# Moving modulation vectors from a state-space scan to the stages behind it

**Trace summary.** The page is one execution under the profiler, slowest core; times in us unless marked ns, Lnnn a source line. Parts: engine busy times, 40 slices in busy tenths (PEclk is TensorE's granted clock), DMA queues, the critical chain, the costliest instruction groups (busy, mean ns, idle before and its releaser), DMA issues.

```text
span 3208.9 us, 55948 instructions
## 1 busy us (share of the span) xinstructions
PE 3125.6 (97%) x23706; PEld 2877.1 (90%) x23706; DVE 1772.8 (55%) x2719; ACT 472.4 (15%) x928; POOL 292.8 (9%) x153
## 2 busy tenths in 40 slices
PE   6899999989999999999999999999999999999999
PEld 3788888878889988898888888899999999999999
DVE  6447844544145355575636854677665565565443
ACT  2104510000001233411310012220000000000000
POOL 0003410000000555320000000000010000000000
PEclk8999999999999999999999999999999999999999
DMA  9874467767574433343344442424544444444443
GB/s 408 338 296 159 187 251 307 291 259 278 209 292 155 149 115 116 122 158 140 123 170 158 158 144 95 141 103 159 186 164 175 160 180 157 172 168 170 159 165 135
DMA packets 51026, 599.51 MB, mean 187 GB/s; under 512 B 9535, under 2 KB 12190, under 8 KB 13342
## 3 DMA queue, kind: packets, MB, share of 16 engines
q1 hardware_dynamic: 50846, 596.88, 48.4%
HBM read 593.70 MB, written 3.16 MB: 186 GB/s over the span
## 4 chain that ended last, share of the span: by engine, by line
PE 92%; DMA 3%; DVE 3%; DVEq 1%; ACT 1%; issue 0%; POOLq 0%; SPq 0%; POOL 0%; ACTq 0%
PE bank L2658 25%; PE bank L787 21%; PE bank L280 17%; PE bank L736 11%; PE bank L310 4%; DMA ring<-in_t_mod 3%; PE bank L733 2%; PE bank L322 2%; PE bank L561 1%; PE aux L1653 1%; PE bank L388 1%; PE bank L551 1%; PE aux L1700 1%; PE aux L1232 1%; PE bank L1250 1%; DMA ring<-in_t_glu 0%
## 5 line engine op out<-in xcount | busy, mean ns | idle before, releaser
L787 PE MATMUL bank<-hT,ring 128*128 128x128 f32 x3776 | 457.9, 276 | 1.0 <-POOLq L1638 1.0
L787 PEld LDWEIGHTS bank<-hT,ring 128*128 128x128 f32 x3776 | 438.6, 192 | 15.4 <-issue 13.7
L2658 PE MATMUL bank<-arena,ring 128*128 128x128 f32 x3440 | 396.4, 275 | 0.0
L2658 PEld LDWEIGHTS bank<-arena,ring 128*128 128x128 f32 x3440 | 390.2, 192 | 0.0
L280 PE MATMUL bank<-arena,ring 128*128 128x256 f32 x1536 | 339.9, 384 | 8.2 <-DVE arena L636 5.5
L280 PEld LDWEIGHTS bank<-arena,ring 128*128 128x128 f32 x1536 | 294.5, 192 | 49.8 <-issue 6.0
L736 PE MATMUL bank<-hT,ring 128*128 128x256 f32 x1472 | 321.8, 380 | 0.0
L736 PEld LDWEIGHTS bank<-hT,ring 128*128 128x128 f32 x1472 | 278.5, 190 | 39.5 <-issue 2.5
L280 PE MATMUL bank<-hT,ring 128*128 128x256 f32 x1024 | 225.3, 382 | 4.5 <-DVE hT L994 4.5
L280 PEld LDWEIGHTS bank<-hT,ring 128*128 128x128 f32 x1024 | 195.4, 192 | 31.7 <-issue 4.5
L787 PE MATMUL bank<-arena,ring 128*128 128x128 f32 x1728 | 207.9, 275 | 1.5 <-DVEq L601 1.5
(11 more groups left out here) (447 smaller groups left out, 3982.1 us busy)
## 6 DMA issues: line engine op xcount, KB each, us to landing
ring<-in_t_mod SPq DMA_DIRECT2D x64, 2048.0 KB, 13.3
ring<-in_t_gu SPq DMA_DIRECT2D x44, 2048.0 KB, 7.5
ring<-in_t_out SPq DMA_DIRECT2D x16, 2048.0 KB, 7.5
ring<-in_t_zs SPq DMA_DIRECT2D x16, 2048.0 KB, 7.6
ring<-in_t_down SPq DMA_DIRECT2D x16, 2048.0 KB, 7.3
ring<-in_t_gdn SPq DMA_DIRECT2D x12, 2048.0 KB, 7.5
ring<-in_t_u SPq DMA_DIRECT2D x8, 2048.0 KB, 9.7
ring<-in_t_z SPq DMA_DIRECT2D x8, 2048.0 KB, 9.4
```

Source lines behind the costliest of these rows:

```text
L787: last = nc.tensor.matmul(out[:, P * at:P * at + P], a[:, j, :], tile_at(b, j), start=j == 0 and q in (0, 3), stop=j == half - 1 and q in ...
L2658: last = nc.tensor.matmul(out[:, P * q:P * q + P], a[:, j, :], b[:, j, :], start=begins and q == 0 and j == 0, stop=ends and q == len(grou ...
```

**Old kernel.**

- time, median of 3: 3212.27 us
- span of the profiled execution: 3208.9 us
- TensorE busy: 3125.6 us (97%)
- VectorE busy: 1772.8 us (55%)
- ScalarE, GpSimd busy: 472.4 us (15%), 292.8 us (9%)
- mean DMA rate: 187 GB/s
- mean granted clock of TensorE: 0.991
- chain that ended last: TensorE 92%, DMA 3%, VectorE 3%

**Computes.**

```python
c_act = jax.nn.silu(c)
for layer in range(DEPTH):                       # DEPTH = 2, N_A = 1
    if layer == N_A:
        kv_shift, kv_scale = jnp.split(c_act @ kv_mod_w + kv_mod_b, 2, axis=-1)
        h_kv = modulate(rmsnorm(x, kv_norm_g), kv_shift, kv_scale)
        shared = nsa_shared_kv(h_kv, w_kv, ...)
    shift, scale, gate = jnp.split(c_act @ mod_w[layer] + mod_b[layer], 3, axis=-1)
    h = modulate(rmsnorm(x, norm_g[layer]), shift, scale)     # h * (1 + scale) + shift
    out = s5_mixer(h, ...) if layer < N_A else nsa_mixer(h, ..., *shared)
    x = x + gate[:, None, :] * out
return rmsnorm(x, final_norm_g)
```

**Change tried.** The scan's rows go, and with them ScalarE's copies and the bias step. Each vector that a later stage needs is formed one stage later than before: `glu` forms KSH, `out` KSC, and the key stage both SH1 and SC1, in eight pairs. The ring's order in the key stage becomes dense, pair, dense, pair, dense, in four turns over the twelve dense slots of `kv` and `kvrow`. The scan's dense slots lie one behind the other and write to two banks in turn.

```diff
-ORDER = [("mod0", 16), ("u", 16), ("z", 16), ("glu", 16), ("out", 16), ("kv", 16), ("kvrow", 4),
+ORDER = [("mod0", 16), ("u", 16), ("z", 8), ("glu", 16), ("out", 16), ("kv", 24), ("kvrow", 4),
          ("cmp", 2), ("q", 16)]
-MIXED = ("u", "z", "glu", "out", "kv", "q")
+MIXED = ("u", "glu", "out", "q")
-PAIRS = {"mod0": 0} | {n: 8 + 4 * k for k, n in enumerate(MIXED)}
-ROWS = ("mod0", "z")
+PAIRS = {"mod0": 0, "u": 8, "glu": 12, "out": 16, "kv": 20, "q": 28}
+PAIR_COUNT = {"u": 4, "glu": 4, "out": 4, "kv": 8, "q": 4}
+KV_DENSE, KV_PAIR = (0, 3, 6), (1, 4)
+KV_COLUMNS = {2: (0,), 3: (1,), 5: (2,), 6: (3,), 8: (4,), 9: (5,), 11: (6, 7)}
...
+        def stream_kv(sp, mod_src):
+            kv, rows = tiles_of("kv"), tiles_of("kvrow")
+            for turn in range(4):
+                for x in range(3):
+                    m = 3 * turn + x
+                    load(sp, *place("kv", m // 4, m % 4), kv(0, m) if m < 8 else rows(0, m - 8))
+                    if x < 2:
+                        p = 2 * turn + x
+                        for (n, r), y in sorted(zip(mod_slots("kv", p // 2, p % 2), range(2))):
+                            load(sp, n, r, mod_src(0, 2 * (PAIRS["kv"] + p) + y))
...
+        def kv_columns(pe, m):
+            for p in KV_COLUMNS.get(m, ()):
+                mod_columns(pe, "kv", p // 2, p % 2)
...
         def act_ssm(act):
...
                     nc.scalar.copy(z_all[:, 2 * m:2 * m + 2, :],
-                                   bank[s][:].rearrange("p (f n) -> p f n", f=2)).then_inc(slot_free[s], 1)
-                    act.wait_ge(rows_ready_m, COUNT["mod0"] + m + 1)
-                    act.wait_ge(cols_ready, COUNT["mod0"] + m)
-                    nc.scalar.copy(rstd[:], z_rows[:, 0:SLOT_COLS]).then_inc(slot_free[row % RING], 1)
+                                   z_bank[m % 2][:].rearrange("p (f n) -> p f n", f=2)).then_inc(slot_free[s], 1)
...
         def pe_ssm(pe):
...
                 if b % 2 == 0:
                     slot_ready(pe, "z", i, k)
-                dense_piece(n % RING, hT, KD * (b % 2), KD)
-                if b % 2 == 0:
                     if m:
-                        old, old_turn = row_place(m - 1)
-                        wait_free(pe, old + RING, old_turn)
-                        mod_row_columns(rstd[:], z_rows[:, 256 + 2 * m - 2:256 + 2 * m])
-                    wait_landed(pe, row, turn)
-                    wait_free(pe, row, turn)
-                    mod_rows(row, z_rows[:, 0:SLOT_COLS])
+                        wait_free(pe, n + 2, r)
+                dense_piece(n % RING, z_bank[m % 2], hT, KD * (b % 2), KD)
...
         def dve_norm1(dve):
             dve_rstd(dve, 1)
             dve_modulated(dve, tiles(B(0)), col("kv_norm_g"), KSC, KSH)
-            dve_mods(dve, "kv")
+            for p in range(PAIR_COUNT["kv"]):
+                if p == 6:
+                    dve_cmp_in(dve)
+                mod_pair(dve, "kv", p // 2, p % 2)
+            dve_mod_bias(dve, "kv")
             dve_modulated(dve, hT[:], col("norm_g", 16, 16), SC1, SH1)
```

More of the change, by code:

```diff
@@ L81 @@
 COUNT = dict(ORDER)
-MIXED = ("u", "z", "glu", "out", "kv", "q")
-DENSE = {n: 0 if n == "mod0" else c // 2 if n in MIXED else c for n, c in ORDER}
+MIXED = ("u", "glu", "out", "q")
+DENSE = {n: 0 if n == "mod0" else 8 if n == "kv" else c // 2 if n in MIXED else c for n, c in ORDER}
 PBASE = {n: sum(DENSE[m] for m, _ in ORDER[:k]) for k, (n, _) in enumerate(ORDER)}
-PAIRS = {"mod0": 0} | {n: 8 + 4 * k for k, n in enumerate(MIXED)}
-ROWS = ("mod0", "z")
+PAIRS = {"mod0": 0, "u": 8, "glu": 12, "out": 16, "kv": 20, "q": 28}
+PAIR_COUNT = {"u": 4, "glu": 4, "out": 4, "kv": 8, "q": 4}
+KV_DENSE, KV_PAIR = (0, 3, 6), (1, 4)
+KV_COLUMNS = {2: (0,), 3: (1,), 5: (2,), 6: (3,), 8: (4,), 9: (5,), 11: (6, 7)}
 LATE = [("zc", 8), ("zs", 16), ("o", 8), ("gdn", 12), ("za", 4), ("qb", 4), ("kb", 4), ("vb", 4),
@@ L105 @@
 ACT_BASE = {n: sum(len(SPLIT[m]) for m in ACTED[:k]) for k, n in enumerate(ACTED)}
-TURNS = {n: 4 * k for k, n in enumerate(m for m in MIXED if m not in ROWS)}
+TURNS = {n: sum(list(PAIR_COUNT.values())[:k]) for k, n in enumerate(PAIR_COUNT)}
 def build(nc, t):
@@ L244, in steps @@
             count = DENSE[name] if count is None else count
+            if name == "kv":
+                for m in range(count):
+                    body(m // 4, m % 4)
+                return
             if count // 4 > 1:
@@ L255, in place @@
         def place(name, i, k):
+            if name in ("kv", "kvrow"):
+                m = 4 * i + k + (DENSE["kv"] if name == "kvrow" else 0)
+                return BASE["kv"] + 7 * (m // 3) + KV_DENSE[m % 3], 0
             return (BASE[name] + 4 * (k // 2) + 3 * (k % 2), 2 * i) if name in MIXED else (BASE[name] + k, i)
         def mod_slots(name, i, k):
+            if name == "kv":
+                first = BASE["kv"] + 7 * i + KV_PAIR[k]
+                return [(first + (1 - x if first % RING == RING - 1 else x), 0) for x in range(2)]
             return [(BASE[name] + 4 * k + (2 - x if name == "q" else 1 + x), 2 * i) for x in range(2)]
@@ L289, in dense @@
                 body(m // 4, m % 4)
-                if m % 2 == 0 and m:
+                if name == "kv":
+                    kv_columns(pe, m)
+                elif m % 2 == 0 and m:
                     mod_columns(pe, name, (m // 2 - 1) // 2, (m // 2 - 1) % 2)
-            mod_columns(pe, name, (pairs - 1) // 2, (pairs - 1) % 2)
+            if name != "kv":
+                mod_columns(pe, name, (pairs - 1) // 2, (pairs - 1) % 2)
+        def kv_columns(pe, m):
+            for p in KV_COLUMNS.get(m, ()):
+                mod_columns(pe, "kv", p // 2, p % 2)
         def dense_slot(pe, name, i, k, act, ready=None):
@@ L303, in dense_slot, with dense_piece @@
             last.then_inc(products, 1)
-        def dense_piece(s, act, first, count):
+        def dense_piece(s, out, act, first, count):
             w = ring[:, s, :].rearrange("p (j n) -> p j n", n=SLOT_COLS)
@@ L309, in dense_piece @@
                 f, j = m // KD, m % KD
-                last = nc.tensor.matmul(bank[s][:, T * f:T * f + T], w[:, j, P * f:P * f + P], act[:, j, :],
+                last = nc.tensor.matmul(out[:, T * f:T * f + T], w[:, j, P * f:P * f + P], act[:, j, :],
                                         start=j == 0, stop=j == KD - 1)
@@ L324, in body @@
                 last.then_inc(products, 1)
+                kv_columns(pe, DENSE["kv"] + k)
             steps(pe, name, body)
-        ACC = {n: (B(1, 0, 1024) if n == "q" else E[:, 0:1024] if n == "u" else E[:, 1024:2048])
+        ACC = {n: (B(1, 0, 1024) if n == "q" else B(2, 0, 1024) if n == "kv" else E[:, 0:1024] if n == "u" else E[:, 1024:2048])
                .rearrange("p (b x n) -> p b x n", b=2, x=2) for n in TURNS}
@@ L376, in dve_mod_bias @@
         def dve_mod_bias(dve, name):
-            dve.wait_ge(acc_used, TURNS[name] + 6)
+            n = 4 * PAIR_COUNT[name]
+            dve.wait_ge(acc_used, TURNS[name] + PAIR_COUNT[name] + 2)
             at = 4 * PAIRS[name]
-            nc.vector.tensor_tensor(mod[:, at:at + 16], A(MOD_BANK[name], 0, 16), col("mod_b", at, 16), ALU.add)
+            nc.vector.tensor_tensor(mod[:, at:at + n], A(MOD_BANK[name], 0, n), col("mod_b", at, n), ALU.add)
             dve.drain()
@@ L412, in body @@
                 s = product_ready(act, name, i, k)
-                at = slice(2 * k, 2 * k + 2) if isinstance(i, int) else ds(8 * i + 2 * k, 2)
+                at = slice(8 * i + 2 * k, 8 * i + 2 * k + 2) if isinstance(i, int) else ds(8 * i + 2 * k, 2)
                 nc.scalar.activation(dst[:, at, :], bank[s][:].rearrange("p (f n) -> p f n", f=2), func,
@@ L418, in wait_drained @@
         def wait_drained(eng, name):
-            n = BASE[name] + COUNT[name] - 1
+            n = place("kv", 1, 3)[0] if name == "kv" else BASE[name] + COUNT[name] - 1
             eng.wait_ge(slot_free[n % RING], n // RING + 2)
@@ L1191, in z_place @@
             n, r = place("z", i, k)
[L1192 to L1198, removed]
+            return i, k, n, r, m
+        z_bank = [bank[0], bank[3]]
         def act_ssm(act):
@@ L1210, in act_ssm @@
                 if b % 2:
-                    i, k, n, m, row, turn = z_place(b)
+                    i, k, n, r, m = z_place(b)
                     s = product_ready(act, "z", i, k)
                     nc.scalar.copy(z_all[:, 2 * m:2 * m + 2, :],
-                                   bank[s][:].rearrange("p (f n) -> p f n", f=2)).then_inc(slot_free[s], 1)
-                    act.wait_ge(rows_ready_m, COUNT["mod0"] + m + 1)
-                    act.wait_ge(cols_ready, COUNT["mod0"] + m)
-                    nc.scalar.copy(rstd[:], z_rows[:, 0:SLOT_COLS]).then_inc(slot_free[row % RING], 1)
+                                   z_bank[m % 2][:].rearrange("p (f n) -> p f n", f=2)).then_inc(slot_free[s], 1)
             finish(SBLOCKS - 1)
@@ L1263, in pe_ssm @@
                     inputs(b + 1)
```

(26 more changed lines are left out.)

**Estimate beforehand.** The prediction took TensorE, never pausing, to bound the scan, and the pairs' landing plus VectorE's work the key stage. Terms -15 + 27 = +12 us, taken as 10 us, gave 3222 us, range 3204 to 3238.

**After the run.** Change in run time: +0.8%.

The kernel became slower: 3240.11 us, the median of 5 executions, against 3211.0 us of the kernel before; the ratio of the executions counted is 1.008 with a 95% interval of 1.0068 to 1.0092. One of the five, 9265.27 us at a mean granted clock of 0.62, is left out of the ratio. The other four lie on two levels: 3224.42 us, and 3239.56, 3240.11 and 3240.58 us. The profiled execution took 3239.56 us (span 3237.4 us) and so shows the upper level.

The account below looks back on a forecast made before the run.

Parts of the forecast that it names:

- The scan gives about 15 us: Scan: removing eight modulation rows and their columns saves TensorE 17.6 us, of which about 15 us come back as gain.
- the 0.2 us a step: Scan: hand-over between VectorE, ScalarE and GpSimd makes the steps stop about 0.2 us short of TensorE's pace.
- Four more column groups, 3.2 us: Key stage: eight modulation pairs replace four, so TensorE pays four more column groups, 4 x 0.79 = 3.2 us.
- The ring loses about 27 us: Key stage: pairs load only after the previous pair leaves; seven more at about 25.5 us end about 27 us later, columns included.
- The way to the other side: Key stage: pairs land in under 8 us through in-order queueing; it loses only 5 us, time 3202 us; faster given 0.14.

**Why the prediction was right and where it was not.**

The change made the kernel some 29 us slower, 3240.11 against 3211.0 us. The main cause is that in the key stage, whose ring now has the order dense, pair, dense, pair, dense in four turns, the third dense tile of each turn comes late. TensorE waits for it 16.2 us in all, and the dense slots behind these waits run partly at the lower clock and take another 8.5 us. The tile stands behind both tiles of a pair. The three are issued within 5 us and can be used 17.3 to 18.7 us after the first of these issues, while TensorE has one dense slot of 13.9 us to fill the time. Two limits hold it back at once: the DMA engines, which are 98% to 100% busy while the three land, and VectorE, which must leave the pair before. Halving VectorE's sums over the pairs took away only 1.1 us of the waits. With the sums halved and this one tile moved ahead of its pair, at the same bytes, all waits were gone and the kernel took 3198 us in six of ten executions, in place of 3222. What the new order brings with the sums in full was not run.

The second cause comes only in some executions, three of the four counted ones: `cmp`, the stage behind, takes 26.5 us in place of 14.4, because two groups of one-column products now stand right ahead of it. With them moved away this level was not seen in five executions. Put ahead of `cmp` in the kernel before, eight such products raised four of six executions by 16 to 18 us.

- **Direction and size: slower was right, the size too small: 3222 us forecast, with 3204 to 3238 as the range.** The median is 2 us above the range's end; the one execution without the slow `cmp` took 3224.42 us. In the trace the scan and `glu` give 17.1 us, where 15 were forecast, and the key stage up to `cmp` loses 29.2, where 27 were forecast. The sum stayed too small because it has no term for `cmp`, 13.2 us, and the some 3 us behind it.
- **The scan gives about 15 us: nearly right.** With the key stage left as before, the kernel took 3192.43 us against 3209.58, 17.2 us less. The steps themselves gave 10.8 us, the scan with its end 11.8, since the hand-over from engine to engine costs more than the 0.2 us a step that I took (two steps need 21.73 us, of which TensorE waits 0.64 and 0.08). I missed the rest: `glu` no longer waits 2.2 us for its tile, and two slots take 27.73 us there where, behind that wait, they took 30.89.
- **Four more column groups, 3.2 us: right in size, wrong in effect.** 0.79 us each, as before. But that two of them stand directly ahead of `cmp` costs some 16 us in three of the four counted executions, the distance of the two levels, which no step of the prediction had.
- **The ring loses about 27 us because a pair's turn-round is landing plus VectorE's 13 us: the loop is there, but it is not the only limit.** The chain of waits of the change does run through this loop, and a pair takes 24.2 us where 25.5 were forecast. The step that failed was that VectorE's part of it sets TensorE's pace: with VectorE's work on the pairs halved, 15.1 of the 16.2 us of waits stayed, and VectorE's sums were gone from the chain. What is left is how much must land between the moment a slot comes free and the moment TensorE has used up what it holds: three tiles in one dense slot's time. Halving the pairs' bytes, with VectorE at full length, left 0.6 us of waits, which fits both limits, since it shortens the loop as well. That the 27 us came so near is in part luck. The last pair ended about 9 us earlier than forecast (836.7 us, and 17.1 us gained before it, against 863). But the stage does not end with its last pair, as I took it to: the last dense slot ends 9 us after it. And 8.5 us of the loss are the clock's, which the forecast did not have.
- **The way to the other side, pairs that land in under 8 us: not met,** but it named a right term. With the pairs' loads halved three of ten executions took 3198.78 to 3200.58 us.
- **The clock: left out of the sum.** In the slots behind the waits the granted clock was 0.71 to 0.83 over ten-microsecond slices, and 0.52 through `cmp`, against 1.00 all through these dense slots and `cmp` before. The Trainium skill, on the page "TensorE: Matmul & The Clock Gate", Part 1, says that the default state is the throttled one and that activity releases it; for the slots behind the waits this trace agrees, 15.58 to 17.08 us against 14.06.

The Trainium skill also says, on the page "DMA: Bandwidth & Descriptors", section "Queues, rings and completion order", that each DMA engine consumes a row's descriptors in ring order. The runs with halved sums agree: the dense tile, issued last of three, could be used 17.2 to 18.4 us after the first issue, and issued first it was never late.

**What to carry to other kernels.**

When work is moved into a stage that streams through a ring, look at the tightest place of the order, not at the mean rate: count the tiles that must land, behind one another, from the moment a slot comes free, and ask whether they do so in the time for which the bottleneck engine still has work. Shortening one of two limits that lie close together, here VectorE's part, brings little. The tile that this engine needs next should stand ahead of those that only a side engine needs. And look at what stands next to the moved work: 1.8 us of one-column products in front of a stage of 60-column ones cost 13 to 18 us through the clock.

**What the runs showed that I had not expected.**

The granted clock of TensorE can fall with no pause at all. In the change's profile it was 1.00 from 840 to 847 us and 0.52 from 847 to 876, with TensorE counted busy throughout but for the 0.4 us that it waited before as well; what stood there were 1.84 us of products of one column and then products of 60 columns. The products of 60 columns alone, behind dense ones, kept it at 1.00 (14.43 us before, and again with the columns moved away). It does not fall in every execution: with the columns ahead of `cmp`, three of the change's four counted executions lay on the upper level, one of five with VectorE's sums over the pairs halved, seven of ten with the pairs' loads halved, four of ten with the third dense tile issued first, four of six in the kernel before with the products added. Without them it was none of five with the columns moved away, none of four with the key stage as before, and none of 43 of the kernel before. What decides it from one execution to the next stays open.
